# Both PV accumulators of a query block in one PSUM bank, and the epilogue of differential attention in five steps taken from a list

## The chip, the cores and the metric

The program runs on all 8 cores of one Trainium2 chip. Each core computes one of the 8 batch entries, with no exchange between cores. The metric is the device time of the slowest core in microseconds (us). TensorE (PE) multiplies matrices, VectorE (DVE), ScalarE (ACT) and GpSimd (POOL) do the rest, and SP issues DMAs.

## What is computed

A decoder block for x of shape (8, 2048, 1024): a SwiGLU feed-forward, then two token mixers side by side (chunkwise retention and causal differential attention) whose outputs are gated and merged, a second feed-forward and a last norm. The change lies in the attention:

```python
def diff_attention(q, k, v, lam):        # q, k: (B, H, 2, S, 64); v: (B, H, S, 128)
    def block(i):                        # 128 queries against all keys
        s = einsum('bhmqd,bhmkd->bhmqk', qb, k) * scale + bias[None, :, None]
        s = where(dist >= 0, s, -inf)
        p = softmax(s, axis=-1)
        a = p[:, :, 0] - lam * p[:, :, 1]
        return einsum('bhqk,bhkd->bhqd', a, v)
...
do = rmsnorm(do, diff_subln[l]) * (1.0 - lam_init)
```

There are 8 heads, 16 query blocks a head (S = 2048), and two maps m = 0, 1 for each. The kernel applies the softmax sums after the product with v: v has a column of ones, so that column 128 of the accumulator is the row sum.

## The kernel before

A small scheduler (`Prog`) records every operation in program order, works out what depends on what, and lets each engine execute its own operations in exactly the order in which they were recorded, with semaphore waits where one depends on another engine or on an earlier result of its own. It looks at PSUM bank by bank, and at SBUF in cells of 128 bytes per partition: two tensors that share a cell depend on each other although they share no byte.

The stages follow each other: norm and feed-forward 1, retention, differential attention (`diffattn`), merge, feed-forward 2, final norm.

In `diffattn` each head h begins with the projections of Q, K and V (512-column matmuls, copied out by ACT and DVE). Then come 16 query blocks qt = 0 to 15. Block qt has qt + 1 key tiles of 128, taken in groups of up to four. A **unit** here is one group for one map m: `qk_exp` puts up to four 128x128 score matmuls in a PSUM bank (three such banks, ps0 to ps2, in turn) and ACT takes their exponential to `d_P` (four buffers); `pv` multiplies that with V into the accumulator. Blocks 0 to 3 have 2 units, 4 to 7 have 4, 8 to 11 have 6, and 12 to 15 have 8, together 80 a head. The scores run two units ahead of PV (LAG = 2). The order on PE is thus: scores of unit u + 2, PV of unit u, scores of unit u + 3, PV of unit u + 1, and so on.

The accumulators of block qt are two banks, ps[3 + 2 * (qt % 2) + m], so two blocks have room. After the last unit of block qt:

- `epilogue(qt)` records nine DVE operations and one POOL operation, a chain in which each needs the one before: two reciprocals of the row sums (lines 821, 823), times minus lambda (L246), scale map 0 (L252), add map 1 (L260), square (L246), sum (L829), mean plus epsilon (L255), the power -0.5 on POOL (L246) and the normalised result `d_n` (L260).
- `epi2(qt - 1)` then records the transposition of the block before (PE, L226, writing ps7) and its copy to `d_dst` (ACT, L242).

The last block's `epi2` stands at the end of the head, and behind it SP's DMA of `d_dst` to DRAM. In the views below a line of a helper stands for many operations: L222 are matmuls, L226 transpositions, L242 ACT's operations. An "epilogue" below is the chain of block qt, and "the transposition of qt" is the PE operation that reads its `d_n`.

Of the kernel before, what the change touches and what calls it, by code (L numbers as in the profile page):

```python
# [9 lines left out]
ALU = mybir.AluOpType  # L10
F32, BF16 = dt.float32, dt.bfloat16
# [6 lines left out]
NT = S // 128  # L18
NB = S // 512
EPS = 1e-6  # L20
# [192 lines left out]
class K:  # L213
# [4 lines left out]
        self.P = Prog(nc)  # L218
        self.rr = {}

    def mm(self, out, lhsT, rhs, start, stop):
        self.P.op("pe", lambda e: e.matmul(out, lhsT=lhsT, rhs=rhs, start=start, stop=stop),  # L222
                  reads=[lhsT, rhs], writes=[out])

    def tr(self, out, in_, ident):
        self.P.op("pe", lambda e: e.transpose(out=out, in_=in_, identity=ident),  # L226
# [489 lines left out]
    def diffattn(self, win_d, qx_d, kx_d, umask, sublnB, neglam, diff_sp):  # L716
        P, ps, hT = self.P, self.ps, self.hT
        A = self.arena
        o = [0]

        def al(name, shape, dtype):
            n = int(np.prod(shape[1:])) * ISZ[dtype]
            t = P.sb(name, shape, dtype, at=A + o[0])
            o[0] += (n + 63) // 64 * 64
            assert o[0] <= self.asz, ("diff arena", o[0], self.asz)
            return t
        Q = [al(f"d_Q{m}", [128, S], BF16) for m in range(2)]
        Kt = [al(f"d_K{m}", [128, S], BF16) for m in range(2)]
        V = al("d_V", [128, NT, 132], BF16)
        NP_ = 4  # L730
        Psb = [al(f"d_P{k}", [128, 512], BF16) for k in range(NP_)]
        osb = [al(f"d_o{k}", [128, 128], F32) for k in range(2)]
        junk = al("d_junk", [128, 128], F32)
        rr = [al(f"d_rr{k}", [128, 8], F32) for k in range(2)]
        nrm = [al(f"d_n{k}", [128, 128], BF16) for k in range(2)]
        dst = [al(f"d_dst{k}", [128, S], BF16) for k in range(2)]
        psT7 = ps[7][:, :].bitcast(BF16)
        self.memset("pool", Q[1][0:64, :], 0.0)
        self.memset("pool", Kt[1][0:64, :], 0.0)
        self.memset("pool", V[:, :, 128:129], 1.0)  # L740
        krows = [(0, 70), (0, 128)]
        LAG = 2

        def sbank():
            return ps[self.rot("dsc", 3)]

        def load_w(hh):
            return self.wload("B", [(win_d[:, O_DQ + hh * 128:O_DQ + (hh + 1) * 128], KC, 128),
                                    (win_d[:, O_DK + hh * 128:O_DK + (hh + 1) * 128], KC, 128),
                                    (win_d[:, O_DV + hh * 128:O_DV + (hh + 1) * 128], KC, 128)])  # L750
        Wn = load_w(0)
        for h in range(8):
            wq, wk, wv = Wn
            self.dma("sp", Q[0][64:70, :], qx_d[h], "dx0", writes=[Q[0][64:70, :]])
            self.dma("sp", Kt[0][64:70, :], kx_d[h], "dx1", writes=[Kt[0][64:70, :]])
            self.dma("sp", Q[1][0:6, :], qx_d[h], "dx2", writes=[Q[1][0:6, :]])
            self.dma("sp", Kt[1][0:6, :], kx_d[h], "dx3", writes=[Kt[1][0:6, :]])
            for tb in range(NB):
                tsl = slice(tb * 512, (tb + 1) * 512)
                bank = sbank()  # L760
                for kc in range(KC):
                    self.mm(bank[:, :], wq[:, kc, :], hT[:, kc, tsl], kc == 0, kc == KC - 1)
                self.act(Q[0][0:64, tsl], bank[0:64, :], AF.Copy, scale=0.125)
                self.act(Q[1][64:128, tsl], bank[64:128, :], AF.Copy, scale=0.125)
                bank = sbank()
                for kc in range(KC):
                    self.mm(bank[:, :], wk[:, kc, :], hT[:, kc, tsl], kc == 0, kc == KC - 1)
                self.cp("dve", Kt[0][0:64, tsl], bank[0:64, :])
                self.cp("dve", Kt[1][64:128, tsl], bank[64:128, :])
            for t4 in range(4):  # L770
                bank = sbank()
                for j in range(4):
                    t_ = t4 * 4 + j
                    tok = slice(t_ * 128, (t_ + 1) * 128)
                    for kc in range(KC):
                        self.mm(bank[:, j * 128:(j + 1) * 128], hT[:, kc, tok], wv[:, kc, :], kc == 0, kc == KC - 1)
                self.cp("act", V[:, t4 * 4:t4 * 4 + 4, 0:128], bank[:, :].rearrange("p (a b) -> p a b", a=4))

            if h + 1 < 8:
                Wn = load_w(h + 1)  # L780

            def pbank(qt, m):
                return ps[3 + 2 * (qt % 2) + m]

            def qk_exp(qt, g0, m):
                r0, r1 = krows[m]
                qs = slice(qt * 128, (qt + 1) * 128)
                kts = list(range(g0, min(g0 + 4, qt + 1)))
                sb_ = sbank()
                for jj, kt in enumerate(kts):  # L790
                    ks = slice(kt * 128, (kt + 1) * 128)
                    diag = (kt == qt)
                    self.mm(sb_[:, jj * 128:(jj + 1) * 128], Kt[m][r0:r1, ks], Q[m][r0:r1, qs], True, not diag)
                    if diag:
                        self.mm(sb_[:, jj * 128:(jj + 1) * 128], self.idb[:, :], umask[:, :], False, True)
                ncol = len(kts) * 128
                pb = Psb[self.rot("dP", NP_)]
                self.act(pb[:, 0:ncol], sb_[:, 0:ncol], AF.Exp)
                return (qt, m, kts, pb)

            def pv(u):
                qt, m, kts, pb = u
                po = pbank(qt, m)
                for jj, kt in enumerate(kts):
                    self.mm(po[:, 0:129], pb[:, jj * 128:(jj + 1) * 128], V[:, kt, 0:129], kt == 0, kt == qt)
                if m == 1 and kts[-1] == qt:
                    epilogue(qt)
                    if qt > 0:
                        epi2(qt - 1)

            def epi2(qt):
                qs = slice(qt * 128, (qt + 1) * 128)
                j2 = qt % 2
                self.tr(psT7[:, 0:128], nrm[j2][:, :], self.idb[:, :])
                self.cp("act", dst[h % 2][:, qs], psT7[:, 0:128])

            def epilogue(qt):
                j2 = qt % 2
                p0, p1 = pbank(qt, 0), pbank(qt, 1)
                r = rr[j2]  # L820
                P.op("dve", lambda e: e.reciprocal(out=r[:, 0:1], in_=p0[:, 128:129]),
                     reads=[p0[:, 128:129]], writes=[r[:, 0:1]])
                P.op("dve", lambda e: e.reciprocal(out=r[:, 1:2], in_=p1[:, 128:129]),
                     reads=[p1[:, 128:129]], writes=[r[:, 1:2]])
                self.tt("dve", r[:, 2:3], r[:, 1:2], neglam[:, :], ALU.mult)
                self.ts("dve", osb[j2][:, :], p0[:, 0:128], r[:, 0:1], ALU.mult)
                self.stt("dve", osb[j2][:, :], p1[:, 0:128], r[:, 2:3], osb[j2][:, :], ALU.mult, ALU.add)
                self.tt("dve", junk[:, :], osb[j2][:, :], osb[j2][:, :], ALU.mult)
                P.op("dve", lambda e: e.reduce_sum(out=r[:, 3:4], in_=junk[:, :], axis=mybir.AxisListType.X),  # L829
                     reads=[junk[:, :]], writes=[r[:, 3:4]])  # L830
                self.ts("dve", r[:, 4:5], r[:, 3:4], 1.0 / 128, ALU.mult, EPS, ALU.add)
                self.tt("pool", r[:, 5:6], r[:, 4:5], self.nhalf[:, 0:1], ALU.pow)
                self.stt("dve", nrm[j2][:, :], osb[j2][:, :], r[:, 5:6], sublnB[:, :], ALU.mult, ALU.mult)

            pending = []
            for qt in range(NT):
                for g0 in range(0, qt + 1, 4):
                    for m in range(2):
                        pending.append(qk_exp(qt, g0, m))
                        if len(pending) > LAG:  # L840
                            pv(pending.pop(0))
            while pending:
                pv(pending.pop(0))
            epi2(NT - 1)
            self.dma("sp", diff_sp[:, :, h, :].rearrange("b p t -> p b t"),
                     dst[h % 2][:, :].rearrange("p (b t) -> p b t", b=8), f"dsp{h % 2}",
                     reads=[dst[h % 2][:, :]], dwrites=[("diff_sp", h)])
# [184 lines left out]
```

How the kernel before makes its waits and increments, by code:

```python
            def run(engname, eng):  # L170
                waited = {}
                nwait = 0
                for i in per_eng[engname]:
                    o = ops[i]
                    req = {}
                    for d in o["deps"]:
                        k, v = sig[d]
                        if v > req.get(k, 0):
                            req[k] = v
                    for k, v in req.items():
                        if waited.get(k, 0) >= v:
                            continue
                        eng.wait_ge(sems[k], v)
                        waited[k] = v
                        nwait += 1
                    ins = o["fn"](eng)
                    if sig[i] is not None:
                        k, v = sig[i]
                        ins.then_inc(sems[k], 16 if k[0] == "dma" else 1)
                self.stats["waits"][engname] = nwait
```

## Time and profile before

| | us |
|---|---|
| median of the 3 runs | 3391.15 |
| lowest and highest run | 3158.09, 3423.67 |
| the profiled execution | 3158.05 |
| its span on the slowest core (core 5) | 3156.3 |
| spans of the 8 cores | 3121.3 to 3156.3 |
| attention stage in that span | 1382.7 to 2110.0 |

Times in the rows are microseconds from the start of the span unless marked ns. "[2.04 <-DVE d_n L260]" behind a row is the time for which its engine was idle before it, and what ended that. Matmul ends are modelled; matmuls overlap, and a row "x4" merges four. PEclk is the granted TensorE clock, 1.00 being 2.4 GHz and 0.50 being 1.2 GHz.

### The profile page before, as it was taken

The numbers are of one execution on the slowest core, as the hardware profiler recorded it, in microseconds if no ns is written. First come the engines' busy times: TensorE is split into PE (matmuls) and PEld (weight loads), VectorE is DVE, ScalarE is ACT, GpSimd is POOL, SyncE is SP. The second block draws the span as 40 slices with busy tenths as digits, with TensorE's granted clock in tenths as the row PEclk, the third lists the DMA queues.
The fourth block names the chain that finished last, engine by engine and source line by source line (L and its number), as shares of the span: only waits on it lengthen the run. The fifth ranks groups of instructions, "written<-read, shape, count | busy, mean of one in ns | idle before, by whom it ended". The sixth has DMA issues, their size and how long they took to land.

```text
span 3156.3 us, 50310 instructions; the slowest of 8 cores (3121.3 to 3156.3 us)
## 1 busy us (share of the span) xinstructions
PE 2557.8 (81%) x17000; PEld 1451.5 (46%) x17000; DVE 1363.6 (43%) x3090; ACT 970.1 (31%) x1865; POOL 210.7 (7%) x316
## 2 busy tenths in 40 slices
PE   3578888986688888857787777758999879999986
PEld 2233333332233434335665555647888523333323
DVE  1233322434454444435444444444555444444445
ACT  1330001002544444435554555541111340010122
POOL 0000000001001010011101111020000000000000
PEclk9889999998899999968788888979999989999997
DMA  7324440336003030021001111028676302221002
GB/s 162 59 39 67 67 67 10 58 47 94 0 14 54 15 60 14 21 35 20 8 13 20 19 20 20 10 62 187 181 192 189 81 1 40 41 41 21 1 1 107
DMA packets 151592, 170.14 MB, mean 54 GB/s; under 512 B 29808, under 2 KB 128624, under 8 KB 147248
## 3 DMA queue, kind: packets, MB, share of 16 engines
q0 software_dynamic: 110096, 85.01, 18.7%
q1 hardware_dynamic: 41248, 81.92, 7.6%
q8 instruction: 144, 2.36, 0.3%
q14 instruction: 104, 0.85, 0.1%
HBM read 230.94 MB, written 20.97 MB: 80 GB/s over the span
## 4 chain that ended last, share of the span: by engine, by line
PE 62%; DVE 17%; issue 8%; DMA 6%; ACT 3%; POOL 3%; DVEq 1%; SPq 0%; ACTq 0%; POOLq 0%
PE ps L222 60%; DVE xT L260 3%; DMA wC<-w_cond 2%; POOL d_rr L246 2%; PE ps L226 2%; DMA xs<-x 2%; DVE r_R L260 2%; DVE ntmp L260 1%; DVE d_o L252 1%; DVE d_o L260 1%; DVE d_n L260 1%; DMA wB<-w_in 1%; ACT hT L242 1%; DVE d_junk L246 1%; DVE d_rr L829 1%
## 5 line engine op out<-in xcount | busy, mean ns | idle before, releaser
L222 PE MATMUL ps<-hT,wA 128*128 128x512 bf16 (+1 forms) x3840 | 814.4, 369 | 78.7 <-DMA wA<-w_in 27.5
L222 PEld LDWEIGHTS ps<-hT,wA 128*128 128x128 bf16 x3840 | 373.7, 98 | 483.3 <-issue 107.9
L260 DVE SCALAR_TENSOR_TENSOR xT<-ps,gatef,xT 128x512 f32<-128x512 f32 (+1 forms) x640 | 389.1, 641 | 181.8 <-PE ps L222 171.7
L222 PE MATMUL ps<-actb,wB 128*128 128x512 bf16 x1408 | 357.1, 389 | 34.2 <-DVE xT L260 16.3
L242 ACT ACTIVATE sa<-ps 128x512 bf16<-128x512 f32 x176 | 104.9, 597 | 892.7 <-PE ps L222 892.7
L246 DVE TENSOR_TENSOR actb<-ps,sa 128x512 bf16<-128x512 f32 x176 | 121.6, 692 | 483.3 <-PE ps L222 477.7
L242 ACT ACTIVATE d_P<-ps 128x512 bf16<-128x512 f32 (+3 forms) x640 | 310.1, 536 | 51.5 <-PE ps L222 44.2
L222 PE MATMUL ps<-d_V,d_P 128*128 128x129 bf16 x2176 | 259.4, 240 | 6.9 <-ACT d_P L242 2.4
L222 PE MATMUL ps<-wB,hT 128*128 128x128 bf16 (+1 forms) x1536 | 197.5, 286 | 81.4 <-DVE r_kT L246 64.0
L222 PE MATMUL ps<-d_Q,d_K 70*128 70x128 bf16 (+1 forms) x2176 | 252.6, 240 | 5.4 <-ACT d_V L242 5.4
L222 PEld LDWEIGHTS ps<-actb,wB 128*128 128x128 bf16 x1408 | 116.2, 98 | 271.4 <-issue 194.9
L222 PE MATMUL ps<-hT,wB 128*128 128x512 bf16 (+1 forms) x1024 | 194.5, 345 | 9.6 <-DMA wB<-w_in 9.6
L222 PEld LDWEIGHTS ps<-wB,hT 128*128 128x128 bf16 x1536 | 109.1, 100 | 160.1 <-issue 112.3
L222 PEld LDWEIGHTS ps<-d_V,d_P 128*128 128x128 bf16 x2176 | 167.1, 108 | 29.0 <-issue 18.6
L222 PEld LDWEIGHTS ps<-d_Q,d_K 70*128 70x128 bf16 (+1 forms) x2176 | 172.5, 108 | 6.6 <-issue 6.6
L222 PE MATMUL ps<-sq,ones 128*128 128x512 f32 x256 | 137.4, 667 | 36.6 <-ACT sq L242 33.4
L226 PE MATMUL ps<-idb,d_n 128*128 128x128 bf16 x128 | 30.2, 236 | 151.9 <-DVE d_n L260 149.3
L222 PEld LDWEIGHTS ps<-hT,wB 128*128 128x128 bf16 x1024 | 103.5, 102 | 87.1 <-issue 31.3
L242 ACT ACTIVATE m_s<-ps 128x256 f32<-128x256 f32 x128 | 49.2, 384 | 289.7 <-PE ps L222 261.6
L222 PE MATMUL ps<-m_gin,wA 128*128 128x256 bf16 x1024 | 123.6, 275 | 0.0
L222 PE MATMUL ps<-wA,hT 128*128 128x512 bf16 x512 | 122.3, 382 | 0.0
L242 ACT ACTIVATE sq<-xT 128x512 f32<-128x512 f32 x128 | 78.8, 626 | 128.9 <-PE ps L222 109.6
(107 smaller groups left out, 2459.8 us busy)
## 6 DMA issues: line engine op xcount, KB each, us to landing
m_gin<-ret_sp SPq DMA_DIRECT2D x32, 1024.0 KB, 6.3
wA<-w_ffn_in POOLq DMA_DIRECT2D x20, 1024.0 KB, 16.3
m_din<-diff_sp SPq DMA_DIRECT2D x32, 512.0 KB, 6.8
wC<-w_cond POOLq DMA_DIRECT2D x12, 1024.0 KB, 11.1
wB<-w_ffn_out POOLq DMA_DIRECT2D x10, 1024.0 KB, 24.4
xs<-x SPq DMA_DIRECT2D x16, 512.0 KB, 4.1
ret_sp<-r_gst SPq DMA_DIRECT2D x32, 256.0 KB, 2.8
out<-ost SPq DMA_DIRECT2D x16, 512.0 KB, 2.7
```

What stands on the lines that cost most here:

```text
L222: self.P.op("pe", lambda e: e.matmul(out, lhsT=lhsT, rhs=rhs, start=start, stop=stop), reads=[lhsT, rhs], writes=[out])
L226: self.P.op("pe", lambda e: e.transpose(out=out, in_=in_, identity=ident), reads=[in_, ident], writes=[out])
L242: self.P.op("act", lambda e: e.activation(out=out, in_=in_, func=func, scale=scale, **kw), reads=reads, writes=writes)
L246: self.P.op(eng, lambda e: e.tensor_tensor(out=out, in0=in0, in1=in1, op=op), reads=[in0, in1], writes=[out])
L252: self.P.op(eng, lambda e: e.tensor_scalar(out=out, in0=in0, scalar1=s1, scalar2=None, op0=op0), reads=reads, writes=[out])
L260: self.P.op(eng, lambda e: e.scalar_tensor_tensor(out=out, in0=in0, scalar=scalar, in1=in1, op0=op0, op1=op1), reads=reads, writes=[out])
L829: P.op("dve", lambda e: e.reduce_sum(out=r[:, 3:4], in_=junk[:, :], axis=mybir.AxisListType.X), reads=[junk[:, :]], writes=[r[:, 3:4]])
```

## The change

Both accumulators of a block now lie in one bank, ps[3 + qt % 4], map 0 in columns 0 to 128 and map 1 in columns 256 to 384, so that four blocks have room. Only the very first PV matmul of the block carries the start flag. One reciprocal reads both row sums, and one multiplication takes both by the new pair `lamvec` = (1, -lambda), written once ahead of the heads. The buffers `d_o`, `d_rr` and `d_n` are four instead of two. The epilogue is cut into five steps (a to e) that go to a list; each call of `pv` takes one step off its head, and ahead of block qt all steps of blocks up to qt - 3 are taken. Step e is the transposition with its copy.

```diff
-            def pbank(qt, m):
-                return ps[3 + 2 * (qt % 2) + m]
+            def pbank(qt):
+                return ps[3 + (qt % 4)]
...
             def pv(u):
                 qt, m, kts, pb = u
-                po = pbank(qt, m)
+                po = pbank(qt)
                 for jj, kt in enumerate(kts):
-                    self.mm(po[:, 0:129], pb[:, jj * 128:(jj + 1) * 128], V[:, kt, 0:129], kt == 0, kt == qt)
+                    self.mm(po[:, m * 256:m * 256 + 129], pb[:, jj * 128:(jj + 1) * 128], V[:, kt, 0:129],
+                            (kt == 0 and m == 0), kt == qt, skip=True)
                 if m == 1 and kts[-1] == qt:
-                    epilogue(qt)
-                    if qt > 0:
-                        epi2(qt - 1)
+                    push_epilogue(qt)
+                if epi_q:
+                    epi_q.pop(0)[1]()
...
+                def st_a():
+                    P.op("dve", lambda e: e.reciprocal(out=r[:, 0:2], in_=po[:, 128:385:256]),
+                         reads=[po[:, 128:385:256]], writes=[r[:, 0:2]])
+                    self.tt("dve", r[:, 2:4], r[:, 0:2], lamvec[:, :], ALU.mult)
+
+                def st_b():
+                    self.ts("dve", ob[:, :], po[:, 0:128], r[:, 2:3], ALU.mult)
+                    self.stt("dve", ob[:, :], po[:, 256:384], r[:, 3:4], ob[:, :], ALU.mult, ALU.add)
...
+                def st_d():
+                    self.tt("pool", r[:, 6:7], r[:, 5:6], self.nhalf[:, 0:1], ALU.pow)
+                    self.stt("dve", nb_[:, :], ob[:, :], r[:, 6:7], sublnB[:, :], ALU.mult, ALU.mult)
+
+                def st_e():
+                    self.tr(psT7[:, 0:128], nb_[:, :], self.idb[:, :])
+                    self.cp("act", dst[h % 2][:, qs], psT7[:, 0:128])
+                for f in (st_a, st_b, st_c, st_d, st_e):
+                    epi_q.append((qt, f))
...
+            def flush_upto(qmax):
+                while epi_q and epi_q[0][0] <= qmax:
+                    epi_q.pop(0)[1]()
...
             for qt in range(NT):
+                flush_upto(qt - 3)
...
-            epi2(NT - 1)
+            flush_upto(NT)
```

PE, head 0, before: the units of block 12 (they write ps3 and ps4) from the middle of the block to the transposition of block 11.

```order
L222 MATMUL ps3<-d_V_126,d_P2_129 128x129 x4
L222 MATMUL ps2<-d_Q1_123,d_K1_125 128x128 x4
L222 MATMUL ps4<-d_V_126,d_P3_130 128x129 x4
L222 MATMUL ps0<-d_Q0_122,d_K0_124 128x128
L222 MATMUL ps0<-umask_54,idb_50 128x128
L222 MATMUL ps3<-d_V_126,d_P0_127 128x129 x4
L222 MATMUL ps1<-d_Q1_123,d_K1_125 128x128
L222 MATMUL ps1<-umask_54,idb_50 128x128
L222 MATMUL ps4<-d_V_126,d_P1_128 128x129 x4
L222 MATMUL ps2<-d_Q0_122,d_K0_124 128x128 x4
L222 MATMUL ps3<-d_V_126,d_P2_129 128x129
L222 MATMUL ps0<-d_Q1_123,d_K1_125 128x128 x4
```

Two rows further on stands the transposition of block 11, `L226 MATMUL ps7<-idb_50,d_n1_137 128x128`, behind the eighth and last PV unit of block 12. PE in the changed kernel, the same place (block 12 writes ps3):

```order
L223 MATMUL ps3<-d_V_126,d_P2_129 128x129 x4
L227 MATMUL ps2<-d_Q1_123,d_K1_125 128x128 x4
L223 MATMUL ps3<-d_V_126,d_P3_130 128x129 x4
L231 MATMUL ps7<-idb_50,d_n3_143 128x128
L227 MATMUL ps0<-d_Q0_122,d_K0_124 128x128
L227 MATMUL ps0<-umask_54,idb_50 128x128
L223 MATMUL ps3<-d_V_126,d_P0_127 128x129 x4
L227 MATMUL ps1<-d_Q1_123,d_K1_125 128x128
L227 MATMUL ps1<-umask_54,idb_50 128x128
L223 MATMUL ps3<-d_V_126,d_P1_128 128x129 x4
```

The transposition of block 11 (it reads d_n3) has moved from behind all eight PV units of block 12 to behind the fourth of them. Counted in PV units between a block's own last unit and its transposition, the order was 2, 2, 2, 4, 4, 4, 4, 6, 6, 6, 6, 8, 8, 8, 8, 0 for blocks 0 to 15 and is now 2, 2, 4, 6, 6, 6, 7, 8, 7, 6, 5, 4, 4, 4, 4, 0.

DVE in the changed kernel, head 0, from the end of block 0's epilogue to the end of block 1's, with the semaphores that each operation waits for:

```order
L265 SCALAR_TENSOR_TENSOR d_n0_140<-d_o0_131,d_rr0_136,sublnB_55 128x128 [waits s_eng_pool]
L829 RECIPROCAL d_rr1_137<-ps4 128x2 [waits s_eng_dve,s_eng_pe]
L251 TENSOR_TENSOR d_rr1_137<-d_rr1_137,d_lamvec_144 128x2 [waits s_eng_act,s_eng_dve]
L257 TENSOR_SCALAR d_o1_132<-ps4,d_rr1_137 128x128 [waits s_eng_dve]
L265 SCALAR_TENSOR_TENSOR d_o1_132<-ps4,d_rr1_137,d_o1_132 128x128 [waits s_eng_dve]
L251 TENSOR_TENSOR d_junk_135<-d_o1_132 128x128 [waits s_eng_dve]
L839 TENSOR_REDUCE d_rr1_137<-d_junk_135 128x1 [waits s_eng_dve]
L260 TENSOR_SCALAR d_rr1_137<-d_rr1_137 128x1 [waits s_eng_dve]
L265 SCALAR_TENSOR_TENSOR d_n1_141<-d_o1_132,d_rr1_137,sublnB_55 128x128 [waits s_eng_pool]
```

DVE keeps its order, block after block and each chain in one piece; the second reciprocal is gone. The second row of block 1's chain has a wait for ACT: `lamvec` begins on the 128-byte cell that also holds the first 64 bytes of `d_dst0`, which ACT's copy of block 0 writes in every head with an even number.

## Rows read from the trace of the kernel before

**Rows 1.** Stretches before, in and after the attention stage; columns as the first row names them.
```profile
core 5: us, PE busy (x) PEld busy (x) DVE busy (x) ACT busy (x) POOL busy (x), PEclk, DMA share, GB/s
1382.70:2110.00 727.30, 553.38 (x6276) 437.46 (x6276) 336.75 (x1218) 398.60 (x868) 96.00 (x157) 0.84 0.12 17
```
**Rows 2.** Waits by engine: who waited for whom, us in total, times, longest us.
```profile
PE ps L226 <- DVE d_n L260: 149.3, 98, 4.0
DVE d_K L267 <- PE ps L222: 104.8, 32, 14.6
```
**Rows 3.** Timeline, DVE, head 0: start us, us, operation [idle before <-releaser].
```profile
1459.46 0.17 DVE L821 RECIPROCAL d_rr<-ps 128x1 f32<-128x1 f32 x1
1459.73 0.17 DVE L823 RECIPROCAL d_rr<-ps 128x1 f32<-128x1 f32 x1
1460.00 0.16 DVE L246 TENSOR_TENSOR d_rr<-d_rr,neglam 128x1 f32<-128x1 f32 x1
1460.27 0.35 DVE L252 TENSOR_SCALAR d_o<-ps,d_rr 128x128 f32<-128x128 f32 x1
...
1462.91 0.35 DVE L260 SCALAR_TENSOR_TENSOR d_n<-d_o,d_rr,sublnB 128x128 bf16<-128x128 f32 x1 [0.80 <-POOL d_rr L246]
1463.44 0.17 DVE L821 RECIPROCAL d_rr<-ps 128x1 f32<-128x1 f32 x1 [0.17 <-DVE d_n L260]
```
**Rows 4.** Timeline, head 0: block 1's transposition, and scores at half clock.
```profile
1427.51 0.27 PE L226 MATMUL ps<-idb,d_n 128*128 128x128 bf16 x1 [2.04 <-DVE d_n L260]
1427.57 0.63 PE L222 MATMUL ps<-d_Q,d_K 70*128 70x128 bf16 x4
1427.87 0.28 ACT L242 ACTIVATE d_dst<-ps 128x128 bf16<-128x128 bf16 x1 [2.03 <-PE ps L226]
1431.79 0.31 PE L222 MATMUL ps<-umask,idb 128*128 128x128 bf16 x1
```
**Rows 5.** Stretches between transpositions: blocks 0 to 11, then 11 to 15 of heads 0 and 7; only `d_n`'s instructions.
```profile
1423.50:1467.40 43.90, 2.61 (x12) 1.09 (x12) 3.86 (x11) 0.78 0.01 2
1467.40:1484.00 16.60, 0.86 (x4) 0.34 (x4) 1.40 (x4) 0.99 0.01 3
...
2092.80:2109.30 16.50, 0.90 (x5) 0.43 (x5) 1.40 (x4) 0.97 0.01 3
```
**Rows 6.** Timeline, head 0, blocks 13 to 15 at full clock.
```profile
1471.37 0.22 PE L226 MATMUL ps<-idb,d_n 128*128 128x128 bf16 x1
1472.05 0.39 PE L222 MATMUL ps<-d_Q,d_K 128*128 128x128 bf16 x4
1472.21 4.07 ACT L242 ACTIVATE d_P<-ps 128x512 bf16<-128x512 f32 x8
1475.52 0.22 PE L226 MATMUL ps<-idb,d_n 128*128 128x128 bf16 x1
1476.16 0.28 ACT L242 ACTIVATE d_dst<-ps 128x128 bf16<-128x128 bf16 x1
1476.32 3.13 ACT L242 ACTIVATE d_P<-ps 128x512 bf16<-128x512 f32 x6
```
**Rows 7.** Timeline, last transposition of heads 0 and 7.
```profile
1484.03 0.27 PE L226 MATMUL ps<-idb,d_n 128*128 128x128 bf16 x1 [3.99 <-DVE d_n L260]
1484.39 0.28 ACT L242 ACTIVATE d_dst<-ps 128x128 bf16<-128x128 bf16 x1 [3.98 <-PE ps L226]
...
2109.27 0.27 PE L226 MATMUL ps<-idb,d_n 128*128 128x128 bf16 x1 [3.80 <-DVE d_n L260]
```
**Rows 8.** Stretches of 6.8 us around a clock change, heads 1, 2, 6 and 7.
```profile
1531.50:1538.30 6.80, 4.32 (x65) 3.62 (x63) 3.92 (x16) 4.54 (x11) 0.94 (x2) 1.00 0.01 2
1538.30:1545.10 6.80, 6.33 (x59) 6.10 (x59) 3.45 (x14) 4.26 (x10) 1.09 (x2) 0.50 0.00 0
...
1627.00:1633.80 6.80, 5.19 (x79) 4.45 (x78) 4.06 (x16) 5.27 (x13) 0.55 (x1) 1.00 0.01 4
...
1978.60:1985.40 6.80, 4.47 (x67) 3.79 (x66) 4.13 (x16) 4.57 (x12) 0.85 (x2) 1.00 0.01 2
2067.40:2074.20 6.80, 4.21 (x64) 3.61 (x63) 3.99 (x16) 4.48 (x10) 0.58 (x2) 1.00 0.01 4
```

More of the change, by code:

```diff
@@ L219, in __init__, with mm @@
         self.rr = {}
-    def mm(self, out, lhsT, rhs, start, stop):
-        self.P.op("pe", lambda e: e.matmul(out, lhsT=lhsT, rhs=rhs, start=start, stop=stop),
-                  reads=[lhsT, rhs], writes=[out])
+    def mm(self, out, lhsT, rhs, start, stop, skip=False):
+        if skip:
+            self.P.op("pe", lambda e: e.matmul(out, lhsT=lhsT, rhs=rhs, start=start, stop=stop,
+                                               skip_group_check=True),
+                      reads=[lhsT, rhs], writes=[out])
+        else:
+            self.P.op("pe", lambda e: e.matmul(out, lhsT=lhsT, rhs=rhs, start=start, stop=stop),
+                      reads=[lhsT, rhs], writes=[out])
     def tr(self, out, in_, ident):
@@ L731, in diffattn @@
         Psb = [al(f"d_P{k}", [128, 512], BF16) for k in range(NP_)]
-        osb = [al(f"d_o{k}", [128, 128], F32) for k in range(2)]
+        osb = [al(f"d_o{k}", [128, 128], F32) for k in range(4)]
         junk = al("d_junk", [128, 128], F32)
-        rr = [al(f"d_rr{k}", [128, 8], F32) for k in range(2)]
-        nrm = [al(f"d_n{k}", [128, 128], BF16) for k in range(2)]
+        rr = [al(f"d_rr{k}", [128, 8], F32) for k in range(4)]
+        nrm = [al(f"d_n{k}", [128, 128], BF16) for k in range(4)]
+        lamvec = al("d_lamvec", [128, 2], F32)
+        self.memset("dve", lamvec[:, 0:1], 1.0)
+        self.cp("dve", lamvec[:, 1:2], neglam[:, :])
         dst = [al(f"d_dst{k}", [128, S], BF16) for k in range(2)]
@@ L811, in epi2, with push_epilogue @@
-            def epi2(qt):
+                    push_epilogue(qt)
+                if epi_q:
+                    epi_q.pop(0)[1]()
+            def push_epilogue(qt):
                 qs = slice(qt * 128, (qt + 1) * 128)
[L813 to L833, printed above, removed]
@@ new lines, in push_epilogue @@
+                j4 = qt % 4
+                po = pbank(qt)
+                r = rr[j4]
+                ob = osb[j4]
+                nb_ = nrm[j4]
+                def st_a():
[5 more added lines that the diff above has]
+                    self.stt("dve", ob[:, :], po[:, 256:384], r[:, 3:4], ob[:, :], ALU.mult, ALU.add)
@@ new lines, in st_c @@
+                def st_c():
+                    self.tt("dve", junk[:, :], ob[:, :], ob[:, :], ALU.mult)
+                    P.op("dve", lambda e: e.reduce_sum(out=r[:, 4:5], in_=junk[:, :], axis=mybir.AxisListType.X),
+                         reads=[junk[:, :]], writes=[r[:, 4:5]])
+                    self.ts("dve", r[:, 5:6], r[:, 4:5], 1.0 / 128, ALU.mult, EPS, ALU.add)
+                def st_d():
+                    self.tt("pool", r[:, 6:7], r[:, 5:6], self.nhalf[:, 0:1], ALU.pow)
+                    self.stt("dve", nb_[:, :], ob[:, :], r[:, 6:7], sublnB[:, :], ALU.mult, ALU.mult)
@@ L835, in diffattn @@
+                def st_e():
[6 more added lines that the diff above has]
+                    epi_q.pop(0)[1]()
+            epi_q = []
             pending = []
             for qt in range(NT):
+                flush_upto(qt - 3)
```

## The prediction, made before the changed kernel ran

> **What bounds the kernel now.** I read the stretches first: the attention stage takes 727.3 of 3156.3 us, about 91 a head, with no engine near full (PE 553 us, DVE 337, ACT 399) and a clock of 0.84 [rows 1]. Everything that the change touches lies there. An idle PE beside an idle DVE means a chain, and the waits name it: PE stands for 149.3 us in 98 of 128 transpositions until `d_n` is written [rows 2]. The timeline of DVE shows why. An epilogue starts 0.1 to 0.2 us after the last has ended: reciprocal to reciprocal is 3.98 us here [rows 3], and from the transposition of block 0 to that of block 11 head 0 takes 43.9 us, 11 periods of 3.99 [rows 5]. Block 11 has nearly five times the matmuls of block 1 and takes the same time, so for twelve blocks the head goes by DVE's chain, and PE waits the rest out (2.04 us at block 1 [rows 4]).
>
> Then it turns. In the last four blocks the transpositions show no idle time, and ACT runs eight exponentials in 4.07 us without a pause [rows 6], 0.50 us each with the last one's 0.60. There ACT and PE set the pace: the four periods from transposition 11 to 15 take 16.6 us in head 0 and 16.5 in head 7 (16.5 to 16.8 in all eight) [rows 5], the last of them with 3.99 us of waiting, because behind block 15 nothing is left to do but its epilogue (3.80 in head 7; the eight mean 3.86) [rows 7]. That number is the key to what follows: it is the time from a block's last PV matmul to its transposition when the chain runs alone.
>
> **The change part by part.**
>
> *DVE's chain.* Since DVE keeps its order and each link waits for the one before, spreading the steps over PV units on paper moves nothing on DVE. What goes is one reciprocal. Start to start it is 0.27 us [rows 3]. The remaining one reads two values instead of one, and the product with `lamvec` two instead of one; no row has that width. The nearest are 0.17 us for 1 and 0.35 for 128 columns [rows 3]; at 0.18/127 us a column the second costs nothing. The least the saving could be is 0.27 less one more fixed 0.17, or 0.10, if the stepped read were to cost a second read; I take 0.27, by the nearer row. The Trainium skill (VectorE: DVE Perf Modes, section "The TRN2 errata — SBUF-src ops pay a fixed extra latency per instruction") has a fixed cost of 120 cycles at 0.96 GHz for a read from PSUM, 126 ns with one element; by that alone 128 operations would give back 16 us rather than 35. The row, which has the gap to the next operation too, decides.
>
> The saving counts where DVE's chain sets the pace: the ten periods up to the transposition of block 10, minus 2.7 us a head. The transpositions of blocks 2 to 8 move later in the order by 2 units or more (1 for block 8), which gives PE more to do while it waits but does not shorten DVE's chain.
>
> *Transpositions moved earlier.* From block 9 on, the list drains faster than it fills. Block 10's now stands one unit ahead of block 11's last, blocks 11 to 14's four units after their own block's last instead of eight. PE executes in order, so the transposition of block 12, say, holds back the second half of block 13. The chain can't end sooner than 3.86 us after block 12's last PV [rows 7]; the four units between take PE and ACT some 2.0 us (4 x 0.50 [rows 6]). So PE waits about 1.9 us at each, and only then does block 13's second half run, after which block 13's chain starts, again from nothing. DVE and PE, which worked side by side, now work in turn.
>
> A period is then 3.86 us plus the time from the transposition to the end of that block's last four units. For that: ACT's copy starts 0.36 us after the transposition [rows 7], the next exponential 0.16 us after the copy's start [rows 6], and of the four units' exponentials two were done during the wait, two remain. With full ones (block 15) that is 0.52 + 0.50 + 0.60, then about 0.35 for the last PV group: 2.0. In blocks 12 to 14 the last two are short (one, two or three tiles of four), and PE's own work decides: 22, 26 and 30 matmuls at 0.057 us each (four take 0.39, one 0.22 [rows 6]) with 0.1 to 0.2 for the transposition and the last one's flight, 1.4, 1.6 and 1.8. Sum of the four periods: 4 x 3.86 + 6.8 = 22.2, where before has 16.6: plus 5.6 a head. The period before them, 10 to 11: the transposition of block 10, one unit (0.55), then the chain, 4.4 instead of 3.95: plus 0.45.
>
> Per head: -2.7 + 5.6 + 0.45 = +3.35; for 8 heads +27 us.
>
> *The shared cell.* In heads 0, 2, 4 and 6 the product in block 1's chain waits for ACT's copy of block 0. The copy ends 0.64 us after the transposition starts (0.36 + 0.28 [rows 4, 7]), which itself follows the end of the chain at once, while the product would be due after one reciprocal, 0.27. With a little for the semaphore 0.5 us, four times: +2. If the copy had a full queue ahead it would be more; its queue is empty there (it waits 2.03 us in [rows 4]).
>
> *Clock.* The four waits of 1.9 us fall into what was a steady full-clock stretch. Rows show both outcomes for such a load: of the eight stretches after the clock rose, those with 64 and 65 matmuls in 6.8 us were followed by 6.8 us at half clock, those with 67 to 79 were not [rows 8]. [...] At half clock a matmul takes 0.107 us (four 0.63, one 0.31 [rows 4]), and the 22 to 30 behind a transposition 1.1 to 1.5 us more. I count one such dip in every second head: +6 (bounds: 0, and the rival below).
>
> *At nothing.* The bigger buffers, and `lamvec`'s two writes once, at the start of the stage, where DVE waits 104.8 us in 32 waits for projections anyway [rows 2]. PV matmuls are as many and as wide as before. Four accumulator banks give room that PE can't use while it is stopped by the transpositions ahead. The ACT copies move with their transpositions; SP's DMA of `d_dst` still stands behind the head's last copy, and POOL's weight load for the next head stands where it stood. If a DMA were late, the projections would wait, and none of this moves one.
>
> Sum: 27 + 2 + 6 = +35 us. The profiled execution takes 3158.05, its span 3156.3. That is the lowest of the three runs (3158.09); the median, 3391.15, is of a run 7% longer, which no trace shows. The forecast is for an execution like the profiled one: **3193 us**, 1.1% slower.
>
> **The rivals.**
> *A: it does what its words say, 12 in 100.* The waits at transpositions of the first twelve blocks shrink and those of the last four stay hidden. For it: transpositions 2 to 8 do move later. Against it: the four-unit distance against a chain of 3.86 us. It needs the chain to end within the 2.0 us of four units, so half as long; or DVE's saving alone to count: 16 x 0.27 x 8 = 35 us, giving 3123. That is the side of faster.
> *B: the clock stays down in the last quarter, 13 in 100.* [...] Then 22 + 26 + 30 + 26 matmuls a head cost 0.05 us more each, 5.2 us, less about 0.8 that lay hidden behind ACT: 8 x 4.4 = 35 instead of the 6: 3222. The Trainium skill (TensorE: Matmul & The Clock Gate, section "A second HAM failure mode: psum-queue depth-cycling") says that short idle times between groups of matmuls in each iteration let the clock go back and forth, which speaks for B; the trace agrees in two heads of eight.
> *C: nothing moves, 12 in 100.* The saving on DVE and the waits cancel, because ACT's and PE's work queued behind the transposition is shorter than I count (the two ready exponentials let PV run at once): 1.0 us instead of 1.7 behind each gives 3193 - 22 = 3171.
> The forecast itself, 3180 to 3212: 55 in 100. The rest is more than one of these at once.
>
> **How the numbers follow.** The range of 8 in 10 has C's and B's times in it and leaves A out: 3163 to 3228. Faster or slower by 2% (about what a measurement of this kernel tells from no change) is below 3095 or above 3221. A stays above 3095 unless more than the reciprocal is saved: faster 0.04. Above 3221 lie half of B and the tails of the forecast with more dips: slower 0.14. Same: 0.82.
>
> **What would show it.** In the profile after: transpositions 11 to 14 of each head with idle times of 1.5 to 2 us, where now there are none; transposition 11 to 15 taking about 22 us instead of 16.6; the ten periods ahead at about 3.7 us; the two-value reciprocal at 0.17 us; PE's total wait for `d_n` up by about 8 us a head at those four places, though less at the early ones; the stage at about 762 us and all else unchanged. A wait of DVE for ACT of about 0.5 us in four heads. Wrong if the last four waits are missing (the order of PE would not bind as I think), if the first ten periods stay at 3.99 (the stepped reciprocal costs a second read), or if the granted clock of the last quarter falls to 0.5.

## The result, and the profile after

The changed kernel is slower by about 1%: the ratio to the kernel before is 1.0096, with a 95% interval of 1.0052 to 1.0141. The median of ten runs is 3201.85 us (lowest 3181.03), that of ten of the kernel before 3160.89 (lowest 3155.55). Some executions of either kernel have one or both dies at a lower clock and are some per cent longer; the ratios leave them out, and the medians do not.

The profiled execution took 3219.26 us. Its slowest core, 3, has 40 us more than before behind the attention stage, where the two kernels are the same: the granted clock is 0.89 there and was 0.94 (matmuls of the feed-forward take 378 ns instead of 369). Other cores have less of that or none. The change is read in its own stage, and there all eight cores agree: 749.8 to 753.3 us where the kernel before has 723.9 to 727.3 (from the first clearing of `d_Q` to the last DMA of `d_dst`). That is plus 26 us. The attention stage and the stretch behind it, core 3 (columns as in [rows 1]), and below them the stretch behind it in the kernel before, core 5:

```profile
core 3: us, PE busy (x) PEld busy (x) DVE busy (x) ACT busy (x) POOL busy (x), PEclk, DMA share, GB/s
1382.70:2133.30 750.60, 532.26 (x6276) 419.75 (x6276) 312.21 (x1092) 396.89 (x868) 96.08 (x157) 0.90 0.12 17
2133.30:3217.00 1083.70, 975.31 (x5440) 549.63 (x5440) 472.39 (x824) 182.21 (x340) 32.04 (x38) 0.89 0.34 83
```
```profile
2110.00:3156.00 1046.00, 930.45 (x5440) 540.55 (x5440) 472.73 (x824) 182.21 (x340) 32.06 (x38) 0.94 0.35 86
```

Against [rows 1]: DVE has 126 operations fewer (128 reciprocals less, two writes of `lamvec` more) and 25 us less work, the clock of the stage is even higher, 0.90 instead of 0.84, and yet the stage is longer. What it waits for, from the costliest groups of the two pages (busy us, mean ns | idle before, most of it by; first the kernel before) and from the waits of the changed kernel, with one row of the kernel before at the end:

```profile
L226 PE MATMUL ps<-idb,d_n 128*128 128x128 bf16 x128 | 30.2, 236 | 151.9 <-DVE d_n L260 149.3
L231 PE MATMUL ps<-idb,d_n 128*128 128x128 bf16 x128 | 29.3, 229 | 190.9 <-DVE d_n L265 136.0
```
```profile
DVE d_rr L829 <- PE ps L223: 140.7, 48, 8.7
PE ps L231 <- DVE d_n L265: 136.0, 87, 4.2
PE ps L231 <- DVE d_rr L829: 54.8, 39, 2.3
```
```profile
DVE d_rr L821 <- PE ps L222: 62.8, 27, 8.4
```

PE stands 190.9 us before transpositions; it was 151.9, of which [rows 2] has 149.3. (The 54.8 put down to L829 are the same wait: that reciprocal starts as `d_n` ends.) And DVE now waits for PE in 48 places, 140.7 us, where it did so for 62.8 us in 27, of which 58 were the first blocks of the eight heads. The new waits are those of blocks 11 to 15.

Where in the head: the transpositions of blocks 10 to 15, head 5, on PE (start, duration, [idle before]), which answer to [rows 6, 7].

```profile
1920.05 0.22 PE L231 MATMUL ps<-idb,d_n 128*128 128x128 bf16 x1 [0.80 <-DVE d_n L265]
...
1924.66 0.27 PE L231 MATMUL ps<-idb,d_n 128*128 128x128 bf16 x1 [1.91 <-DVE d_n L265]
...
1931.09 0.22 PE L231 MATMUL ps<-idb,d_n 128*128 128x128 bf16 x1 [1.45 <-DVE d_n L265]
...
1936.69 0.22 PE L231 MATMUL ps<-idb,d_n 128*128 128x128 bf16 x1 [1.62 <-DVE d_n L265]
...
1942.45 0.22 PE L231 MATMUL ps<-idb,d_n 128*128 128x128 bf16 x1 [1.61 <-DVE d_n L265]
...
1948.56 0.27 PE L231 MATMUL ps<-idb,d_n 128*128 128x128 bf16 x1 [3.87 <-DVE d_n L265]
```

Transpositions 11 to 14, which waited for nothing in [rows 6], now wait 1.4 to 1.9 us each, and the four periods take 23.9 us, not 16.6. The stretches from transposition 0 to 10 and 11 to 15, heads 1 and 5 (only `d_n`'s instructions, columns as in [rows 5]):

```profile
1515.70:1551.90 36.20, 2.31 (x11) 0.98 (x11) 3.51 (x10) 0.87 0.01 2
1556.40:1579.10 22.70, 0.87 (x5) 0.42 (x5) 1.41 (x4) 1.00 0.00 1
1884.50:1920.00 35.50, 2.31 (x10) 0.95 (x10) 3.51 (x10) 0.87 0.01 2
1924.70:1948.60 23.90, 0.92 (x5) 0.39 (x5) 1.41 (x4) 0.93 0.01 2
```

The table has the mean over the eight heads, in us, from the starts of the transpositions in each trace:

| kernel | 0 to 10 | 10 to 11 | 11 to 15 (least) | 0 to 15 |
|---|---|---|---|---|
| before | 40.2 | 4.0 | 16.6 (16.5) | 60.8 |
| changed | 36.2 | 4.5 | 23.5 (22.7) | 64.2 |
| e1_pack_only | 36.2 | 3.7 | 16.8 (16.7) | 56.7 |
| e2_move_only | 40.1 | 4.5 | 23.8 (23.0) | 68.4 |
| e3_cells | 35.0 | 4.5 | 23.6 (23.1) | 63.0 |
| e5_before_cells | 37.7 | 3.7 | 16.8 (16.7) | 58.2 |

The first ten periods are 4.0 us shorter, the last five 7.4 longer.

How a late period runs now, head 1, from the transposition of block 12 to that of block 13 (start, duration, operation, [idle before]):

```profile
1561.70 0.22 PE L231 MATMUL ps<-idb,d_n 128*128 128x128 bf16 x1 [1.44 <-DVE d_n L265]
...
1562.19 3.94 ACT L247 ACTIVATE d_P<-ps 128x256 bf16<-128x256 f32 x8
...
1563.16 0.28 PE L223 MATMUL ps<-d_V,d_P 128*128 128x129 bf16 x2
...
1563.62 0.17 DVE L829 RECIPROCAL d_rr<-ps 128x2 f32<-128x2 f32 x1 [2.06 <-PE ps L223]
...
1566.81 0.35 DVE L265 SCALAR_TENSOR_TENSOR d_n<-d_o,d_rr,sublnB 128x128 bf16<-128x128 f32 x1 [0.80 <-POOL d_rr L251]
1567.31 0.22 PE L231 MATMUL ps<-idb,d_n 128*128 128x128 bf16 x1 [1.63 <-DVE d_n L265]
```

Read it as a relay. The transposition starts at 1561.70; block 13's last PV matmuls start at 1563.16; only then can its chain begin (DVE was idle for 2.06 us), which ends at 1567.16; PE has worked off the next four units by then and waits 1.63 us. Each engine waits for the other once in a period.

### The profile page after: what moved, and what is told of

It is laid out like the page before. It is cut to its first block, busy times and chain, and to the rows that moved or that the text cites. A ratio compares the mean times of both kernels' runs of the same rounds, so it can differ in the third digit from the quotient of the medians.

```text
span 3217.4 us, 49891 instructions; the slowest of 8 cores (3158.2 to 3217.4 us)
## 1 busy us (share of the span) xinstructions
PE 2582.1 (80%) x17000; PEld 1443.5 (45%) x17000; DVE 1338.4 (42%) x2964; ACT 968.3 (30%) x1865; POOL 210.7 (7%) x316
## 4 chain that ended last, share of the span: by engine, by line
PE 61%; DVE 18%; issue 8%; DMA 6%; POOL 3%; ACT 3%; DVEq 1%; SPq 0%; ACTq 0%; POOLq 0%
PE ps L227 59%; DVE xT L265 3%; POOL d_rr L251 2%; DMA wC<-w_cond 2%; DMA xs<-x 2%; PE ps L231 2%; DVE r_R L265 1%; DVE d_o L257 1%; DVE d_o L265 1%; DVE d_junk L251 1%; DVE ntmp L265 1%; DVE d_rr L839 1%; DMA wB<-w_in 1%; ACT hT L247 1%; DVE d_n L265 1%
## 5 line engine op out<-in xcount | busy, mean ns | idle before, releaser
L227 PE MATMUL ps<-hT,wA 128*128 128x512 bf16 (+1 forms) x3840 | 842.5, 378 | 79.8 <-DMA wA<-w_in 27.7
L227 PEld LDWEIGHTS ps<-hT,wA 128*128 128x128 bf16 x3840 | 380.5, 100 | 505.3 <-issue 202.6
L227 PE MATMUL ps<-actb,wB 128*128 128x512 bf16 x1408 | 366.9, 399 | 29.6 <-DVE xT L265 15.8
L227 PE MATMUL ps<-wB,hT 128*128 128x128 bf16 (+1 forms) x1536 | 197.3, 286 | 81.6 <-DVE r_kT L251 64.2
L223 PE MATMUL ps<-d_V,d_P 128*128 128x129 bf16 x2176 | 248.6, 233 | 12.9 <-ACT d_P L247 9.5
L227 PE MATMUL ps<-d_Q,d_K 70*128 70x128 bf16 (+1 forms) x2176 | 238.2, 232 | 5.0 <-ACT d_V L247 5.0
L231 PE MATMUL ps<-idb,d_n 128*128 128x128 bf16 x128 | 29.3, 229 | 190.9 <-DVE d_n L265 136.0
L227 PE MATMUL ps<-sq,ones 128*128 128x512 f32 x256 | 144.8, 707 | 36.3 <-ACT sq L247 33.5
L223 PEld LDWEIGHTS ps<-d_V,d_P 128*128 128x128 bf16 x2176 | 159.0, 104 | 32.8 <-issue 23.3
L227 PEld LDWEIGHTS ps<-d_Q,d_K 70*128 70x128 bf16 (+1 forms) x2176 | 164.1, 104 | 6.2 <-issue 6.2
## 6 DMA issues: line engine op xcount, KB each, us to landing
wB<-w_ffn_out POOLq DMA_DIRECT2D x10, 1024.0 KB, 23.5
```

## The experiments

**The late transpositions put back.** Everything of the change but the list: steps a to d are recorded at once, and e stands where it stood.

```diff
                 if m == 1 and kts[-1] == qt:
                     push_epilogue(qt)
-                if epi_q:
-                    epi_q.pop(0)[1]()
+                    flush_upto(qt - 1)
...
-                for f in (st_a, st_b, st_c, st_d, st_e):
-                    epi_q.append((qt, f))
+                for f in (st_a, st_b, st_c, st_d):
+                    f()
+                epi_q.append((qt, st_e))
...
             for qt in range(NT):
-                flush_upto(qt - 3)
```

> The changed kernel with its bank packing, its single reciprocal and its four buffers, but with the steps a to d recorded at once and step e of block qt - 1 behind the last unit of block qt, as before the change. Theory T (the place of the late transpositions costs the time, the shorter chain on DVE saves some): blocks 0 to 10 take 36 us as in the changed kernel, blocks 11 to 15 take 16.6 us as before, so a head takes 56.6 instead of 60.7: 8 x 4.1 = 33 us less than before, 3125 us, ratio 0.990. Rival P (sharing a bank between the two maps, or the chip's clock, is what costs): the last four periods stay at 22 us or more, 3180 us, ratio 1.008.

Measured: ratio 0.9901 (0.988 to 0.9923), lowest run 3122.39 us. The transpositions of blocks 11 to 14 in head 1 and the stretch of the four periods:

```profile
1553.94 0.22 PE L231 MATMUL ps<-idb,d_n 128*128 128x128 bf16 x1
...
1558.12 0.22 PE L231 MATMUL ps<-idb,d_n 128*128 128x128 bf16 x1
...
1562.36 0.22 PE L231 MATMUL ps<-idb,d_n 128*128 128x128 bf16 x1
...
1566.69 0.22 PE L231 MATMUL ps<-idb,d_n 128*128 128x128 bf16 x1
```
```profile
1553.90:1570.80 16.90, 0.87 (x4) 0.41 (x5) 1.41 (x4) 1.00 0.00 1
```

No idle time before any of the four, and 16.9 us. The first ten periods keep their 36.2. So the shared bank costs nothing that these periods show, and theory T gives the time to within 3 us. P falls.

**The same move, alone, in the kernel before.**

```diff
                 if m == 1 and kts[-1] == qt:
                     epilogue(qt)
-                    if qt > 0:
+                    if 0 < qt < 11:
                         epi2(qt - 1)
+                nu[0] += 1
+                if nu[0] in MOVED:
+                    epi2(MOVED[nu[0]])
...
+            nu = [0]
+            MOVED = {47: 10, 52: 11, 60: 12, 68: 13, 76: 14}
```

> The kernel before, with nothing changed but the places of the transpositions of blocks 10 to 14, which stand 5, 4, 4, 4, 4 units behind their block's end as in the changed kernel instead of 6, 8, 8, 8, 8. Theory T: the ten first periods stay at 39.9 us, the next takes 4.5, the last four 22.7 or, with a fall of the clock in one head of two, 23.9: 66.5 to 68 a head instead of 60.7, plus 46 to 58 us, 3205 to 3216, ratio 1.015 to 1.018. Rival P: nothing of the packing is here, so the time stays at 3158, ratio 1.00.

Measured: ratio 1.0212 (1.0193 to 1.023), 3222.03 us. Head 5, the transpositions of blocks 11 to 14, and the stretches 0 to 10 and 11 to 15 of the same head:

```profile
1957.57 0.22 PE L226 MATMUL ps<-idb,d_n 128*128 128x128 bf16 x1 [1.83 <-DVE d_n L260]
...
1962.89 0.22 PE L226 MATMUL ps<-idb,d_n 128*128 128x128 bf16 x1 [1.46 <-DVE d_n L260]
...
1968.49 0.22 PE L226 MATMUL ps<-idb,d_n 128*128 128x128 bf16 x1 [1.60 <-DVE d_n L260]
...
1974.37 0.22 PE L226 MATMUL ps<-idb,d_n 128*128 128x128 bf16 x1 [1.77 <-DVE d_n L260]
```
```profile
1912.80:1953.00 40.20, 2.41 (x10) 1.00 (x10) 3.52 (x10) 0.75 0.01 2
1957.60:1980.50 22.90, 0.83 (x4) 0.32 (x4) 1.41 (x4) 1.00 0.01 2
```

The waits are those of the changed kernel, to within 0.2 us. Moving five transpositions a head costs 2.1%, some 10 us more than the top of what T expected (a ratio of 1.018): the last four periods take 23.0 us at full clock, not 22.7, and in five of eight heads, not four, the clock fell on the way (0.85 to 0.93 over the four periods) and they took 23.7 to 24.8; in one more it fell at no cost in time. Together the two runs split the result: the rest of the change is worth minus 1%, the move plus 2%. ACT's copy moves with each transposition, in the changed kernel and here; no run moves the one without the other, so the 2% are the price of both. The wait itself stands on PE, in the rows above.

**Each small tensor in a cell of its own**, in the changed kernel:

```diff
-        rr = [al(f"d_rr{k}", [128, 8], F32) for k in range(4)]
+        rr = [al(f"d_rr{k}", [128, 32], F32) for k in range(4)]
...
-        lamvec = al("d_lamvec", [128, 2], F32)
+        lamvec = al("d_lamvec", [128, 32], F32)
```

> The changed kernel with each d_rr and lamvec filled up to 128 bytes, so that none shares a 128-byte cell with another tensor. Theory T2: the two lengths of DVE's period (3.45 and 3.65 us in turn) come from the wait of every second reciprocal for the block before, whose d_rr lies in the same cell; all periods become 3.45. The wait of about 0.6 us in block 1 of heads 0, 2, 4, 6 goes as well. 5 x 0.2 x 8 + 4 x 0.6 = 10 us less than the changed kernel, ratio to before 1.005. Rival: the alternation comes from the PE or ACT side (units per block), and 3.65 stays.

Measured: ratio 1.0054 (1.0036 to 1.0072). In the changed kernel DVE's periods alternate, 3.45 and 3.65 us. Its rows for the last link of one block and the first of the next, twice (head 1):

```profile
1533.76 0.35 DVE L265 SCALAR_TENSOR_TENSOR d_n<-d_o,d_rr,sublnB 128x128 bf16<-128x128 f32 x1 [0.80 <-POOL d_rr L251]
1534.02 0.16 DVE L829 RECIPROCAL d_rr<-ps 128x2 f32<-128x2 f32 x1
...
1537.21 0.35 DVE L265 SCALAR_TENSOR_TENSOR d_n<-d_o,d_rr,sublnB 128x128 bf16<-128x128 f32 x1 [0.80 <-POOL d_rr L251]
1537.66 0.17 DVE L829 RECIPROCAL d_rr<-ps 128x2 f32<-128x2 f32 x1
```

The first reciprocal starts 0.26 us after `d_n`'s start, so before that operation has ended; the second, which must wait for it because `d_rr` of both blocks lies in one cell, 0.45 us after. With cells of their own all start early:

```profile
1894.05 0.35 DVE L265 SCALAR_TENSOR_TENSOR d_n<-d_o,d_rr,sublnB 128x128 bf16<-128x128 f32 x1 [0.80 <-POOL d_rr L251]
1894.32 0.17 DVE L829 RECIPROCAL d_rr<-ps 128x2 f32<-128x2 f32 x1
...
1897.50 0.35 DVE L265 SCALAR_TENSOR_TENSOR d_n<-d_o,d_rr,sublnB 128x128 bf16<-128x128 f32 x1 [0.80 <-POOL d_rr L251]
1897.77 0.16 DVE L829 RECIPROCAL d_rr<-ps 128x2 f32<-128x2 f32 x1
```

The ten periods take 35.0 us instead of 36.2. T2 holds, and DVE no longer waits for ACT in block 1: its period is 3.45 us in all four of those heads. The last four periods stay at 23.6 us, so the late blocks don't go by DVE's own pace.

**The same in the kernel before**: only `d_rr0` and `d_rr1` filled up, by the same one-line edit.

> The kernel before with nothing changed but d_rr0 and d_rr1 filled up to 128 bytes, so that they no longer share a cell. Theory T2 (part of the changed kernel's gain on DVE is that with four small d_rr only every second reciprocal waits for the block before): the first reciprocal of a block starts 0.2 us earlier, the ten first periods go from 39.9 to 38 us, the last four stay at 16.6; 10 to 11 x 0.2 x 8 = 16 to 18 us less, 3139 us, ratio 0.995. Rival: the removed reciprocal alone made the whole difference of 0.35 to 0.45 us a period, and the shared cell costs nothing here: ratio 1.000.

Measured: ratio 0.9942 (0.9927 to 0.9958). The first reciprocal now starts 0.27 us behind `d_n`'s start (0.46 in the kernel before):

```profile
1893.29 0.35 DVE L260 SCALAR_TENSOR_TENSOR d_n<-d_o,d_rr,sublnB 128x128 bf16<-128x128 f32 x1 [0.80 <-POOL d_rr L246]
1893.56 0.16 DVE L821 RECIPROCAL d_rr<-ps 128x1 f32<-128x1 f32 x1
```

96 bytes of padding a buffer are worth 0.6%, and the ten periods go from 40.2 to 37.7 us. Beside e3_cells this also prices the reciprocal by itself: with cells of their own in both kernels, the ten periods take 37.7 us with two reciprocals a block and 35.0 with one, 0.27 us a period.

**Transpositions two blocks late.** As e1_pack_only, with one line:

```diff
-                    flush_upto(qt - 1)
+                    flush_upto(qt - 2)
```

> As e1_pack_only, but step e of block qt - 2 behind the last unit of block qt, so that PE may be up to two blocks ahead of DVE. Theory T: with room DVE's chain runs without a stop while PE and ACT work ahead; the last four blocks, which ACT bounds at 4.2 us each, begin earlier. A head takes about 55 instead of 56.6: 3112 us, ratio 0.985. Rival: each engine's own work sets the pace already in e1_pack_only, and nothing more is to be had: 3125, ratio 0.990.

Measured: ratio 0.9829 (0.9808 to 0.985), lowest run 3099.4 us. A head takes 54.0 us from first to last transposition where e1_pack_only has 56.7, and from head to head it is 82.2 us instead of 85.5 (core 7). T holds; the rival's 0.990 lies outside. Here the change's four banks and buffers are in use, since PE may be two blocks ahead. Whether two would have done for this order was not tried.

**DVE works through POOL's part.** On top of that, filled cells, and the last link of block k behind the first four of block k + 1:

```diff
-                for f in (st_a, st_b, st_c, st_d):
-                    f()
+                st_a()
+                st_b()
+                if late_d:
+                    late_d.pop()()
+                st_c()
+                late_d.append(st_d)
+                if qt == NT - 1:
+                    late_d.pop()()
                 epi_q.append((qt, st_e))
```

POOL's power has moved from `st_d` to the end of `st_c`.

> e4_two_blocks with filled cells and with a changed order on DVE: the last operation of block k's epilogue (it waits for POOL) stands behind the first four of block k + 1, so that DVE works through POOL's 0.65 us. Theory T3 (DVE's chain sets the pace of the first ten blocks): their period falls from 3.55 to about 2.9 us, until ACT and PE bound it from block 9 or 10 on; a head takes about 49 us instead of 54, 8 x 5 = 40 us less than e4_two_blocks: 3062 us, ratio 0.971. Rival: at half clock PE already bounds blocks 5 to 8 and the clock rises no earlier; then 2 us a head are gained: 3086, ratio 0.978.

Measured: 3041.21 and 3037.31 us beside 3154.93 to 3160.19 for the kernel before, a ratio of about 0.963; two runs are too few for an interval. That is more than expected. DVE's period fell to 2.41 us, not 2.9, in the first five blocks:

```profile
1503.18 0.17 DVE L831 RECIPROCAL d_rr<-ps 128x2 f32<-128x2 f32 x1
...
1504.18 0.35 DVE L265 SCALAR_TENSOR_TENSOR d_o<-ps,d_rr,d_o 128x128 f32<-128x128 f32 x1
1504.45 0.34 DVE L265 SCALAR_TENSOR_TENSOR d_n<-d_o,d_rr,sublnB 128x128 bf16<-128x128 f32 x1
1504.71 0.28 DVE L251 TENSOR_TENSOR d_junk<-d_o 128x128 f32<-128x128 f32 x1
...
1505.49 0.15 DVE L260 TENSOR_SCALAR d_rr<-d_rr 128x1 f32<-128x1 f32 x1
1505.59 0.17 DVE L831 RECIPROCAL d_rr<-ps 128x2 f32<-128x2 f32 x1
```

(These rows are of e7_tail, which has the same order there.) The 0.80 us for which DVE stood before `d_n` are gone, and since neighbours are now of different blocks they also start closer: `d_n` 0.27 us behind `d_o`, `junk` 0.26 behind `d_n`, where a dependent pair takes 0.45, and the reciprocal 0.10 behind L260. That is the whole step from 3.45 to 2.41. T3 holds for those blocks, with a larger price than I gave it; but the periods are 2.6 to 2.8 us at block 6 and 3.2 to 3.9 from block 7 to 10. There PE waits at no transposition and is busy for 15.5 of the 16.1 us from transposition 5 to 10 of head 1 (ACT 15.0), so DVE stops setting the pace at block 6, not at block 9 or 10 as expected. A head takes 45.5 us, not 49.

**The end of a head behind the next head's projections.**

```diff
+            def finish(h=h, epi_q=epi_q):
+                while epi_q:
+                    epi_q.pop(0)[1]()
+                self.dma("sp", diff_sp[:, :, h, :].rearrange("b p t -> p b t"),
...
+            tail.append(finish)
+        tail.pop()()
```

`tail.pop()()` is also called behind the projections of the next head.

> e6_interleave with the last two transpositions of a head, their copies and the DMA recorded behind the projections of the next head. Theory T: the 3.8 us for which PE waits at the end of each head for the last epilogue vanish behind the projections in seven of eight heads, and the clock need not fall there: 7 x 3.8 = 27 us less than e6_interleave, 3036 us, ratio 0.962. Rival: the projections run at half clock for just as long after the last blocks, or their copies on DVE wait for the epilogue, and half is lost again: 3048, ratio 0.966.

Measured: ratio 0.9519 (0.9485 to 0.9553), median of four runs 3002.7 us. That is faster than both kernels. The attention stage takes 572 to 574 us on every core instead of 724 to 727. The stretch from transposition 13 of head 1 over the projections of head 2:

```profile
1533.97:1560.00 26.03, 24.32 (x238) 15.93 (x235) 9.34 (x24) 10.89 (x23) 3.22 (x4) 1.00 0.40 54
```

PE is busy for 24.3 of 26.0 us at full clock where [rows 7] has a hole of 3.99. Some 36 us are gained on e6_interleave, 27 were expected: from head to head it is 69.5 instead of 74.9 us. In e6_interleave PE waits 1.8 and 1.8 us at the last two transpositions and begins the projections at half clock (head 1):

```profile
1548.90:1552.30 3.40, 3.08 (x8) 1.30 (x10) 0.00 (x0) 0.28 (x1) 2.10 (x3) 0.50 0.76 73
```

In e7_tail that stretch runs at full clock, and one wait of about 1.0 us is left, before block 15's transposition, which needs ACT's copy of block 14 out of the same bank, ps7. The waits explain 2.6 of the 5.4 us; the clock explains more of it, and how much was not measured apart.

## Why the prediction was right or wrong

**The base.** Against the median of 3391.15 that stood on the table, 3193 us reads as 5.8% faster, and the kernel went the other way. The forecast was made against the profiled execution's 3158, and the text said slower by 1.1%; ten runs put the median of the kernel before at 3160.89. So the trace's own time was the right base. The first step that failed is how the forecast was put: where the median on the table lies 7% above the trace, a time in us means two things, and the ratio to the trace's own time, 1.011, should have led. The measured ratio is 1.0096. In the sum two terms are mis-sized, DVE's chain most, and their errors have opposite signs; that the total came so close is in part luck.

**Late transpositions: right, and the main term.** Expected 22.2 us for the last four periods; the heads without a fall of the clock take 22.7 to 22.8, plus 6.2 instead of 5.6. PE's waits at transpositions 11 to 14 are 6.4 us a head where about 8 were expected. The four periods are 5.26, 5.54, 5.81 and 6.15 us where 5.26, 5.46, 5.66 and 5.86 were counted: block 15's last PV ends some 2.3 us behind the transposition, not 2.0. e2_move_only shows the mechanism alone, e1_pack_only its absence. Period 10 to 11 is 4.5 us (4.4 expected).

**DVE's chain: right in direction, too small. This is the step of the sum that failed.** Expected minus 2.7 us for ten periods, or minus 2.45 with the shared cell of `lamvec` (2 us over 8 heads); measured minus 4.0, with that wait inside. The removed reciprocal is right: 0.26 us of 3.91 to 3.65 in the changed kernel, 0.27 a period between e5_before_cells and e3_cells, and the two-value one takes 0.16 to 0.17, so the second value costs nothing. What failed is the paragraph "At nothing", which puts the bigger buffers there without a look at their cells: with four `d_rr` only every second block shares its cell with the block before, and the other half starts 0.19 us earlier, some 1.0 us in ten periods. The cell of `d_rr` alone is worth 2.5 us a head in the kernel before, where every block shares it (e5_before_cells). I had named the shared cell of `lamvec` and passed over that of `d_rr`. The 2.6 and 1.0 us, less 0.3 for `lamvec`, leave 0.7 of the 4.0 open: before, the periods are 4.02 us in the mean, not 3.91, and which of their longer ones go was not followed up. In e5_before_cells a like part is open, 0.6 of its 2.5 us over 10 x 0.19. The fixed cost of 126 ns in the Trainium skill (VectorE: DVE Perf Modes, section "The TRN2 errata — SBUF-src ops pay a fixed extra latency per instruction") is too little here: the operation itself takes 0.16 to 0.17 us. The row of 0.27, with the gap in it, gave the right price.

**The shared cell of `lamvec`: right.** Block 1 in head 0:

```profile
1422.69 0.16 DVE L251 TENSOR_TENSOR d_rr<-d_rr,d_lamvec 128x2 f32<-128x2 f32 x1 [0.67 <-ACT d_dst L247]
```

0.67 us where 0.5 was expected, four times.

**Clock: right in size, by a choice that no run shows.** That it would fall in one head of two had no row behind it: in the kernel before, [rows 8] have such a fall in two of the eight. On core 3 the granted clock over the last four periods was 0.92 to 0.93 in five heads, each 1.0 to 1.7 us longer, and 1.00 in the three others; the mean over heads is 0.8 us, 6 in all, as counted. The rival with the clock down throughout (B) did not come.

**The rivals.** A needed the waits hidden; they were not. C needed 1.0 us behind each transposition where 1.7 was counted; measured 1.4 to 2.3.

**The sum.** 8 x (-4.0 + 0.5 + 7.0) = +28, less some 2 us between heads, gives the stage's plus 26; 35 were forecast, and 762 us for the stage where it takes 750 to 753. DVE's term was too small by 1.5 us a head. The late term, with its falls of the clock, was too small by 0.6 (7.0 where 5.6 and 0.75 were counted), which makes part of it good.

## What to carry to other kernels

When an operation is moved on an engine that works in order, count the work between the point at which its input begins to be made and the operation itself, and compare that with the length of the chain: four units of 0.5 us could not cover 3.9 us, eight could. A list that takes off one step a call sets that distance by its fill level, not by need; here it made the early blocks' distance longer, where nothing was gained (the ten periods are 36.2 us with it and, in e1_pack_only, without it), and the late ones' shorter. More buffers bring little until the order lets someone use them: on the same four banks and buffers the old place of the transposition gave a ratio of 0.990 and a place one block later 0.983. With filled cells and DVE's chains interleaved on top, it was nearly 4% (e6_interleave), and those two are not the banks' doing.

## What the runs showed of the hardware that was not expected

A VectorE operation that needs nothing of the one before starts ahead of that one's end: 0.26 to 0.27 us behind the start of an operation of 0.35 us, against 0.45 with a wait on it. So a false dependence between neighbours on the same engine, which shows no idle time in the changed kernel's row at 1537.66 above, costs 0.19 us each time, here 0.6% of the kernel (e5_before_cells), and interleaving two chains gains more than the gap that one sees (1.04 us a period for a gap of 0.80). And a higher mean clock is no sign of a faster stage: 0.90 after, 0.84 before, with the stage 26 us longer. Most of the difference lies in the first ten periods, which DVE bounds. There the changed kernel has 0.87 in head 1, and e1_pack_only 0.73 for periods of the same length in the mean of the heads:

```profile
1513.80:1550.30 36.50, 2.47 (x11) 1.03 (x11) 3.52 (x10) 0.73 0.01 2
```

What raises the clock there stays open. It is not that PE waits less before the transpositions: e1_pack_only waits less than the changed kernel, 89 against 108 us up to transposition 10, and has the lower clock.
